# A decoder trunk on one core: the prologue reordered by feature tiles

**Profiler page.** The page is one execution under the profiler, slowest core; times in us unless marked ns, Lnnn a source line. Parts: engine busy times, 40 slices in busy tenths (PEclk is TensorE's granted clock), DMA queues, the critical chain, the costliest instruction groups (busy, mean ns, idle before and its releaser), DMA issues.

```text
span 2942.6 us, 33026 instructions
## 1 busy us (share of the span) xinstructions
PE 2886.6 (98%) x12756; PEld 2322.4 (79%) x12756; DVE 1820.0 (62%) x2252; ACT 1043.3 (35%) x1340; POOL 339.8 (12%) x486
## 2 busy tenths in 40 slices
PE   7999999999999999999999999999999999999999
PEld 5778888777777888888888787876766888888887
DVE  6666557655547877686856354245454887768673
ACT  5112133322324333333335344334244433333331
POOL 1000000100002000111111001122121200011110
PEclk8999999999999999999999999999999999999999
DMA  6557556663222444654412324455352244475441
GB/s 237 172 200 252 190 176 224 227 225 119 77 71 92 156 152 158 227 209 165 144 43 100 115 77 143 143 129 118 87 117 80 97 172 157 148 259 183 136 136 58
DMA packets 186861, 439.48 MB, mean 149 GB/s; under 512 B 12977, under 2 KB 74852, under 8 KB 186724
## 3 DMA queue, kind: packets, MB, share of 16 engines
q0 software_dynamic: 61616, 222.34, 22.8%
q1 hardware_dynamic: 125108, 215.26, 22.0%
HBM read 314.09 MB, written 123.34 MB: 149 GB/s over the span
## 4 chain that ended last, share of the span: by engine, by line
PE 91%; DVE 4%; DMA 2%; ACT 2%; issue 1%; POOL 0%; SPq 0%; DVEq 0%; ACTq 0%; POOLq 0%
PE ps L2559 7%; PE ps L2557 7%; PE ps L2558 7%; PE ps L2721 6%; PE ps L2723 6%; PE ps L2725 6%; PE ps L2853 4%; PE ps L2391 4%; PE ps L2387 4%; PE ps L2390 4%; PE ps L2483 3%; PE ps L2487 3%; PE ps L2486 3%; PE ps L2347 3%; PE ps L2353 3%; PE ps L2350 3%
## 5 line engine op out<-in xcount | busy, mean ns | idle before, releaser
L2721 PE MATMUL ps<-z_hi,w_hi 128*128 128x512 f32 x768 | 298.8, 389 | 0.0
L2723 PE MATMUL ps<-z_lo,w_hi 128*128 128x512 f32 x768 | 298.8, 389 | 0.0
L2725 PE MATMUL ps<-z_hi,w_lo 128*128 128x512 f32 x768 | 298.8, 389 | 0.0
L2557 PE MATMUL ps<-h_hi,w_hi 128*128 128x512 f32 x576 | 224.4, 390 | 0.0
L2559 PE MATMUL ps<-h_hi,w_lo 128*128 128x512 f32 x576 | 224.1, 389 | 0.0
L2558 PE MATMUL ps<-h_lo,w_hi 128*128 128x512 f32 x576 | 224.1, 389 | 0.0
L2387 PE MATMUL ps<-z_hi,w_hi 128*128 128x512 f32 x512 | 203.5, 397 | 0.0
L2391 PE MATMUL ps<-z_hi,w_lo 128*128 128x512 f32 x512 | 199.4, 390 | 0.0
L2390 PE MATMUL ps<-z_lo,w_hi 128*128 128x512 f32 x512 | 199.2, 389 | 0.0
L1516 DVE TENSOR_TENSOR w_lo<-w_raw,w_hi 128x2048 fp32r<-128x2048 f32 x52 | 118.9, 2286 | 112.2 <-ACT w_hi L992 112.2
L1794 DVE SCALAR_TENSOR_TENSOR xT<-ps,ada,xT 128x512 f32<-128x512 f32 x128 | 93.9, 748 | 147.4 <-PE ps L2391 147.4
(11 more groups left out here) (386 smaller groups left out, 6643.5 us busy)
## 6 DMA issues: line engine op xcount, KB each, us to landing
t_s<-misc POOLq DMA_DIRECT2D x28, 1792.0 KB, 6.9
misc<-t_s POOLq DMA_DIRECT2D x98, 512.0 KB, 4.1
misc<-w_ada SPq DMA_DIRECT2D x80, 512.0 KB, 4.8
w_raw<-w_mlp_in SPq DMA_DIRECT2D x32, 1024.0 KB, 5.4
w_raw<-ret_w_in SPq DMA_DIRECT2D x24, 1024.0 KB, 7.9
x_s<-xT SPq DMA_DIRECT2D x12, 1024.0 KB, 6.5
xT<-x_s SPq DMA_DIRECT2D x12, 1024.0 KB, 11.1
a_bufs<-w_mlp_out SPq DMA_DIRECT2D x12, 1024.0 KB, 22.7
```

The costliest lines, as they stand in the source:

```text
L2557: MM(out, hi, b_hi[:, k, :], start=k == 0 and i in (0, 1, 3), stop=False, skip_group_check=True)
L2721: MM(bank[at + m], hi, ring_b(z_hi, slot)[:, cols], start=first and i not in (2, 4, 5), stop=False, skip_group_check=True)
L2723: MM(bank[at + m], hi, ring_b(z_lo, slot)[:, cols], start=False, stop=False, skip_group_check=True)
L2725: mm = MM(bank[at + m], lo, ring_b(z_hi, slot)[:, cols], start=False, stop=last, skip_group_check=True)
```

**Old kernel.**

| what | value |
|---|---|
| time, median of 3 | 2940.03 us |
| time of the profiled execution | 2944.18 us |
| its span | 2942.6 us |
| TensorE busy | 2886.6 us, 98% of the span |
| VectorE busy | 1820.0 us, 62% |
| ScalarE busy | 1043.3 us, 35% |
| mean granted TensorE clock | 0.994 |
| chain that ended last | TensorE 91%, VectorE 4%, DMA 2%, ScalarE 2% |

**Reference program.**

```python
c_act = jax.nn.silu(c)
ada = c_act @ w_ada[layer] + b_ada[layer]                 # (1024) @ (1024 x 6144)
sh1, sc1, g1, sh2, sc2, g2 = jnp.split(ada, 6, axis=-1)
h = rms_norm(x, norm_mix_gain[layer]) * (1 + sc1) + sh1   # 1024 tokens x 1024 features
proj = h @ ret_w_in                                       # 1024 x 6144
q, k = rotary(q, positions), rotary(k, positions)         # sine and cosine of the positions
```

**Change tried.**

- The positions are loaded after x; their angles, sine and cosine are made after h and the second pair's weights, not at the start.
- x is turned token tile by token tile as it lands. ScalarE takes the squares, two tiles' roots at a time (now as 128x2 columns) and every second copy to xT; VectorE makes the other copies and multiplies by the root into `xr`.
- The shift and scale parts of w_ada come in four slabs of 256 columns (both parts, 2 MB). The first is multiplied on TensorE alone, the others in half on TensorE, the rest on VectorE (`part`). Each slab gives shift and scale of two feature tiles, and h of those is made at once, in whole tiles of 1024 tokens: h_hi and the unrounded h on ScalarE, the low part on VectorE.
- TensorE does the first two units with feature tiles outside: both units and both halves of a tile, then the next tile.

```diff
@@ sync
-            sp.wait_ge(stage_dma[5], 16)
-            for n in range(2):
-                sp.dma_start(ada_first[:, 4 * n:4 * n + 4, :],
-                             in_w(w_ada[0])[:, 4 * n:4 * n + 4, 0:D]).then_inc(ada_first_loaded[n], 16)
+            def load_slab(g, w):
+                sp.dma_start(slabs[g][:, w], in_w(w_ada[0])[:, :, w * D + g * 256:w * D + g * 256 + 256])\
+                  .then_inc(slab_loaded[g % 3 + g // 3][w], 16)
+
+            sp.wait_ge(stage_dma[4], 16)
             sp.wait_ge(mean_ready, 1)
             load_pair(0, 0, in_pair(ret_w_in, 0), first=True)
...
+            for g in range(2):
+                load_slab(g, 0)
+                load_slab(g, 1)
+            sp.wait_ge(a_full, 4)
+            sp.wait_ge(sq_ready, 4)
+            load_slab(2, 0)
+            load_slab(2, 1)
...
             load_pair(1, 1, in_pair(ret_w_in, 256), first=True)
+            sp.wait_ge(columns_full, 2)
+            load_slab(3, 0)
+            load_slab(3, 1)
@@ scalar
+            def first_h(k):
+                act.wait_ge(mod_done, k // 2 + 1)
+                if k == 0:
+                    act.wait_ge(xn_ready, 16)
+                scale, shift = mod[:, 0, k:k + 1], ada[:, ADA0 + k:ADA0 + k + 1]
+                nc.scalar.activation(h_hi[:, k, :], xr[:, k, :], ACT.Identity, scale=scale, bias=shift)\
+                  .then_inc(h_hi_done, 2)
+                nc.scalar.activation(xr[:, k, :], xr[:, k, :], ACT.Identity, scale=scale, bias=shift).then_inc(h_made, 1)
+            for j in range(4):
+                x_square(2 * j)
+                x_square(2 * j + 1)
+                x_root(j)
+                act.wait_ge(a_full, 2 * j + 2)
+                nc.scalar.activation(xT[:, :, token_tile(2 * j + 1)], turned(2 * j + 1), ACT.Copy).then_inc(a_free, 2)
+            prep(0, 0, first=True)
+            for k in range(KT):
+                first_h(k)
+            prep(1, 1)
+            evac(A_QK, 0, A_QK % 2, E_QK)
+            evac(A_QK, 1, (A_QK + 1) % 2, E_QK)
             act.wait_ge(angle_ready, 2)
             nc.scalar.activation(sinT[:], sinT[:], ACT.Sin).then_inc(c_trig_done, 1)
             nc.scalar.activation(cosT[:], cosT[:], ACT.Sin, scale=-1.0, bias=float(np.pi / 2)).then_inc(c_trig_done, 1)
...
+            prep(W_QK + 2, 0)
+            evac(A_QK, 2, A_QK % 2, E_QK)
+            evac(A_QK, 3, (A_QK + 1) % 2, E_QK)
@@ vector
+            def part(g, w):
...
+                slab, acc, count = slabs[g][:, w], ada_part[:, w, :], (KT, KT // 2)[w]
+                chain(TS(acc, slab[:, 0, :], c_act[:, 0:1], None, ALU.mult))
+                for kt in range(1, count):
+                    ins = STT(out=acc, in0=slab[:, kt, :], scalar=c_act[:, kt:kt + 1], in1=acc, op0=ALU.mult, op1=ALU.add)
+                    if kt + 1 < count:
+                        chain(ins)
+                ins.then_inc(part_done, 1)
...
+            first_columns(0)
+            prep(0, 0)
+            first_low(0)
+            part(1, 0)
+            first_low(1)
+            part(1, 1)
+            first_columns(1)
+            for g in (2, 3):
+                part(g, 0)
+                first_low(2 * g - 2)
+                part(g, 1)
+                first_low(2 * g - 1)
+                first_columns(g)
+            first_low(6)
+            first_low(7)
+            prep(W_QK + 1, 1)
+
             TWO_PI = 2 * np.pi
...
-            dve.wait_ge(c_trig_done, 1)
-            for k in range(KT):
-                ada_tile(0, k)
-            prep(0, 0)
...
-            normed(0, 0, 8)
-            prep(W_QK + 1, 1)
-            normed(0, 8, 16)
@@ tensor
+                first_slab()
...
+                high(0, (0, 1))
+                low(0, (0, 1))
+                for g in (1, 2, 3):
+                    half_slab(g)
+                    if g > 1:
+                        high(2 * g - 2, (0, 1))
+                        low(2 * g - 2, (0, 1))
+                    high(2 * g - 1, (0, 1))
+                    slab_parts(g)
+                    low(2 * g - 1, (0, 1))
+                for u in range(2):
+                    for k in (6, 7):
+                        high(k, (u,))
+                        m = low(k, (u,))
+                    m.then_inc(a_full, 1)
...
-            in_body(0, W_QK, A_QK, b=0)
+            first_units()
+            for j in (2, 3):
+                in_unit(W_QK + 1, 1, j % 2, A_QK + j, (A_QK + j) % 2)
```

More of the change, by code:

```diff
@@ L119, in build @@
         ((h_hi, h_lo), (rq, rk, rv, rg, rdec, qdec, rs, k_tok, qd), (q1, k1, q2, k2, fv, fog, row_mask), (out_stage,),
-         (ada_first,), (a_bufs,), (_, xa_hi, _, xa_lo)) = region(
+         (x_dump, slab_h, xr), (a_bufs,), (_, xa_hi, _, xa_lo)) = region(
             64 * 1024,
@@ L128, in build @@
             [("out_stage", [P, 8, S], F32)],
-            [("ada_first", [P, 2 * KT, S], F32)],
+            [("x_dump", [P, 4, S], F32), ("slab_h", [P, 2, KT, 2 * P], F32), ("xr", [P, KT, S], F32)],
             [("a_bufs", [P, 4, 8 * HALF], F32)],
@@ L166, in build @@
         x_sums = sb("x_sums", [P, 8])
+        x_rstd = sb("x_rstd", [P, 8])
         f_bias = sb("f_bias", [FOX_HEADS, 1])
@@ L171, in build @@
         rstd = low_tiles[:, 0, :]
-        ada_row = misc[0:1, 4, :]
         rows_a, rows_b = low_tiles[0:112, 1, 0:P], low_tiles[0:67, 1, P:2 * P]
@@ L180, in build @@
         ada_acc = misc[:, 2, :]
-        ada_rest = misc[:, 3, :]
+        ada_part = low_tiles[:, 1, HALF:S].rearrange("p (a n) -> p a n", n=2 * P)
+        slab_m, slab_s = (t[:, 0:4, :].rearrange("p (w a) (b n) -> p w (a b) n", w=2, n=2 * P) for t in (misc, stage))
+        slabs = (slab_h[:], slab_m, slab_s, slab_m)
         y_ret = misc[:, 0:2, :].rearrange("p a (b n) -> p (a b) n", n=HALF)
@@ L204, in build @@
         ada_ps, ada_ps_v, ada_ps_g = bank[6], bank[0], bank[3]
-        first_stat_ps = pair[0]
         def stat_ps(a, hf):
@@ L252, in build @@
         w_loaded = [sem(f"w_loaded{i}") for i in range(2)]
-        ada_first_loaded = [sem(f"ada_first_loaded{i}") for i in range(8)]
-        ada_row_full, ada_row_done, ada_rest_done = sem("ada_row_full"), sem("ada_row_done"), sem("ada_rest_done")
+        slab_loaded = [[sem(f"slab_loaded{n}_{w}") for w in range(2)] for n in range(3)]
+        part_done, columns_full = sem("part_done"), sem("columns_full")
+        x_evacuated, h_made = sem("x_evacuated"), sem("h_made")
         ada_loaded = [sem(f"ada_loaded{i}") for i in range(2)]
@@ L373, in build, with token_tile, turned, norm_ps @@
         squared = misc[:, 0:2, :]
+        def token_tile(t):
+            return slice(t * P, (t + 1) * P)
+        def turned(t):
+            return pair[t % 3].rearrange("p (k n) -> p k n", n=P)
+        def norm_ps(t):
+            return bank[6 + t // 2 % 2][:, t % 2 * P:(t % 2 + 1) * P]
+        def mod_ps(g):
+            return bank[4 + g % 2]
         T_SLOT = 4
-        ADA_PIECES = ((0, 2), (2, 4), (4, 5), (5, 6), (6, 7), (7, 8))
-        ROW_PIECES = 2
+        FIRST_ROOTS = 3
         LAST_OG_ORDER, LAST_OG_FREE = (1, 4, 7, 2, 0, 3, 5, 6), 4
@@ L589, in ada_load @@
             def ada_load(chunk, k, w, col):
-                sp.wait_ge(ada_acc_done, chunk * 8 + (k - 9))
+                if isinstance(chunk, int) and chunk == 2 and k < 2:
+                    sp.wait_ge(columns_full, 4)
+                else:
+                    sp.wait_ge(ada_acc_done, chunk * 8 + (k - 17))
                 sp.dma_start(ada_raw[:, k % 2, :], w[k * P:(k + 1) * P, bass.ds(col, 1024)])\
                   .then_inc(ada_loaded[k % 2], 16)
-            sp.wait_ge(stage_dma[5], 16)
-            for n in range(2):
-                sp.dma_start(ada_first[:, 4 * n:4 * n + 4, :],
-                             in_w(w_ada[0])[:, 4 * n:4 * n + 4, 0:D]).then_inc(ada_first_loaded[n], 16)
+            def load_slab(g, w):
+                sp.dma_start(slabs[g][:, w], in_w(w_ada[0])[:, :, w * D + g * 256:w * D + g * 256 + 256])\
+                  .then_inc(slab_loaded[g % 3 + g // 3][w], 16)
+            sp.wait_ge(stage_dma[4], 16)
             sp.wait_ge(mean_ready, 1)
             load_pair(0, 0, in_pair(ret_w_in, 0), first=True)
[L601 to L605, removed]
+            for g in range(2):
[5 more added lines that the diff above has]
+            load_slab(2, 1)
+            sp.wait_ge(a_full, 7)
+            sp.wait_ge(sq_ready, 7)
             load_pair(1, 1, in_pair(ret_w_in, 256), first=True)
+            sp.wait_ge(columns_full, 2)
+            load_slab(3, 0)
+            load_slab(3, 1)
             def body(p, srcs, chunk, w_a, col_a):
@@ L613, in body @@
                         ada_load(chunk, k, w_a, col_a)
-            with sp.Fori(0, 3) as i:
+            body(W_QK, [in_pair(ret_w_in, 512 + 256 * j) for j in range(2)], 2, w_ada[0], 2048)
+            with sp.Fori(1, 3) as i:
                 body(i * 2 + W_QK, [in_pair(ret_w_in, i * 512 + 512 + 256 * j) for j in range(2)],
@@ L1009, in half_root @@
```

(196 more changed lines are left out.)

4 lines of the change are left out of this document (2 added, 2 removed).

**Predicted.** TensorE, busy 98% of the span, bounds the kernel; about 10 us won at the start are mostly given back through VectorE's chain (82 to 85 us against 84.76), moving the end 0 to 3 us: 2938 us, range 2930 to 2947.

**Effect.** About level: a run takes 0.39% more time than it did.

| | before | after |
|---|---|---|
| time, median of 5 runs each | 2941.77 us (2937.32 to 2945.02) | 2952.25 us (2950.05 to 2955.38) |
| ratio to before, 95% interval | | 1.0039 (1.0025 to 1.0054) |
| span of the profiled execution | 2942.6 us | 2950.7 us |
| first large product starts | 52.97 us | 39.45 us |
| first rotary step starts (in the chain) | 84.76 us | 94.03 us |

A forecast was written before the change was run, and what follows sets the result against it.

The forecast's parts named there:

- this path: VectorE chain after the first units: evacuation, w_hi, w_lo, rotary, modulation of chunk 2; TensorE waits 6.1 us in two waits.
- the price of the angles: On VectorE, behind the h tiles and ahead of the rotary: 8.7 us, plus some 3 of sine and cosine.
- the front that was to pay for them: Kernel start: first large product near 31 us instead of 52.97, h tiles done near 64; about 10 us won.
- TensorE's lead is given back: At the chunk 2 wait: TensorE comes earlier and waits longer; of about 10 us won, the end moves 0 to 3.
- it can begin near 31 us: First large product on TensorE: near 31 us instead of 52.97, x normed while landing, first slab giving two feature tiles.
- the sign: Whole kernel: 2938 us; chances faster by over 0.2% 0.20, within 0.2% 0.62, slower by over 0.2% 0.18.
- the slabs: Three 256-column slabs paced by VectorE: twelve steps of 0.55 us, two low halves of about 1.2, columns; 9 to 10 each.
- the last h tile at 64 us: End of the h tiles on VectorE: three slabs and the last two tiles end near 64 us.
- The terms behind it: From last h tile to rotary: w_hi 1.9, w_lo 2.3, angles 8.7, sine and cosine 3, w_hi 1.9, w_lo 2.3.
- TensorE's first two units near 67 to 70: End of TensorE's first two units: near 67 to 70 us instead of 79.5, so about 10 us won there.
- The way to slower: One-column products between large ones lower the clock; each slab waits 3 to 5 us for TensorE, about 2952 us in all.

**Why the prediction was wrong.**

**The main cause.** The change moved the angles, sine and cosine of the positions from the first microseconds, where VectorE was free, to behind the h tiles, and so onto the path of VectorE that sets the end: last h tile, angles, sine and cosine, w_hi and w_lo of the third pair, rotary, modulation of chunk 2, for which TensorE waits. The rotary starts at 94.03 us instead of 84.76, and TensorE's wait for chunk 2 grows from 3.0 to 11.0 us. The prediction had this path and the price of the angles on it. What failed is the front that was to pay for them: the last h tile was to end near 64 us, and it ended at 76.4, no earlier than in the kernel before (76.0). With the angles alone put back early, in a gap that VectorE has in the changed kernel, it took 2943.55 us, which is 1.0006 (0.9997 to 1.0015) of the kernel before. With the angles alone made late in the old kernel it took 2948.91 us against 2942.19, a ratio of 1.0017 (1.0007 to 1.0027).

**Right in the end, wrong on the way: TensorE's lead is given back.** The prediction said that TensorE would come earlier and wait longer for the modulation of chunk 2, since the chain runs through VectorE there. The first large product came 13.5 us earlier, and the two waits grew from 6.1 to 14.0 us. But the lead was gone before the wait: TensorE came to it at 114.17 us, where it had come at 113.10. The wait grew because VectorE's sum of chunk 2 came 9.0 us later (its last step at 123.84 us against 114.80). That the end hangs on this sum, and not on when TensorE comes to it, held: in the kernels before and after and in three variants of them the time from there to the end was 2826 to 2828 us, while TensorE came to the wait between 108.3 and 114.2 us.

**Wrong: "it can begin near 31 us".** This step failed, and the sign with it. It counted with the data and the norm of x, which were ready by 24.3 us, named no price for the first slab's columns, and left too little for them. Those are 64 instructions with one column each, and they took 13.78 us, 215 ns each, at a granted clock of 0.50; in the kernel before, sixteen such took 1.95 us, 122 ns each, at a granted clock of 1.00, so that an estimate from those two rows is 7.8 us at that pace. Even so the first large product would have come near 33.5 us (an estimate: 22.94, where these instructions begin, plus 7.8, plus the 2.7 from their end to the first large product), so the clock is the larger part of the miss and not all of it. The first large product came at 39.45 us. With three quarters of this slab's products moved to VectorE, which was waiting, it came at 33.85, and the kernel took 2946.43 us, 5.8 us less than the changed one.

**Right in size, in part by luck: the slabs.** Nine to ten microseconds were said for each of the three, as VectorE's own work; they took 30.2 us together (39.45 to 69.65). Of these, 5.0 us are VectorE's waits for columns (0.85, 0.97 and 3.20), so that its own work was about 8.4 us a slab. VectorE's 256-column steps took 0.52 us (3.61 for seven), with 0.55 estimated.

**Wrong by the addition: the last h tile at 64 us.** It came at 76.4: 8.4 us late from the first product, the rest from the last two tiles, 6.8 us from the last columns to the last low half, where the addition left about 3 (64 less 31 and three times 10). There ScalarE set the pace, with two passes over each tile (four of 1.2 us, 70.41 to 75.06); the prediction had priced VectorE alone. The terms behind it were a little high (20 us said, 17.6 measured from the last h tile to the rotary): the second pair's w_hi began 1.4 us before the last low half ended, and sine and cosine took 2.0 us and not 3, since the sine's table was loaded while the angles were made. 76.4 plus 17.6 is the 94.03; the prediction had 82 to 85. Of the 17.6 the angles, sine and cosine are the larger part, 10.7 us; the second pair's w_lo, which the old kernel made between its halves of h, is 2.8. The start of the rotary was the right place to look at, and a front that ran 12 us late turned the small gain there into a loss of 9.3 us.

**"TensorE's first two units near 67 to 70".** They were done at about 80.6 us, where they had been done at 79.5. The slabs and the last two tiles set their pace, and the early start bought nothing even before the chain.

**The way to slower.** It was named with its time, about 2952 us, and put down to the lower clock in the products between the slabs, which would make each slab wait 3 to 5 us. That the time came out so is luck: these waits were 0.85, 0.97 and 3.20 us, 5.0 together, the longest behind a stretch at the lower level (0.50 from 61 to 67 us). The clock was low in the first slab above all. By the rates of 215 and 122 ns its share there is 6.0 us (64 times 93 ns), an estimate. The run in which the first slab was shared gained 5.8 us, but by fewer one-column products and not by the clock, which was 0.50 there too; so it does not measure this share. And with the angles early the kernel was as fast as before (1.0006), with the first slab at 0.50 as ever.

Either half of the loss can be taken away by itself, 8.7 us by early angles and 5.8 by a faster first slab, and the two do not add up to the 10.5: with the angles early the rotary starts right behind the units' last evacuation, as it did before the change, and the slow front costs nothing that could be measured.

Not tried: angles early and the first slab shared together, and another order of rotary and chunk 2 on VectorE.

**What to carry to other kernels.**

Work that is moved out of the start does not vanish: look where it lands, and whether the engine there already carries the chain that a later wait hangs on. An earlier start of the busiest engine is worth something only if the next thing it waits for comes earlier too; sum that other engine's program up to the wait first. A long wait of the busiest engine tells how far it is ahead of what it waits for, not what the time will be: here it was longer (11.5 against 11.0 us) in the changed kernel with its first slab shared, which was 5.8 us faster than the changed kernel as it is.

**What the runs showed of the hardware.**

TensorE's clock stayed at its lower level through work that the profile counts as fully busy: in the kernel after, 62 one-column instructions and 62 weight loads in 13 us, busy 13.00 us, granted clock 0.50. Before them the granted clock was 1.00 from 5 to 21 us and 0.97 from 21 to 23, with two idle times of 1.9 and 1.2 us, up to 21.03 and 22.94 us. Behind the 512-column products that followed, the same one-column instruction took 115 ns in place of 215 (sixteen in 1.84 us from 44.11 us on, granted clock 1.00 from 44 to 46). Products of 512 columns took 0.43 us from start to start at first, 0.23 from 46 to 58 us, when the clock had risen, and 0.43 again from 61 to 67, at 0.50. The Trainium skill ("TensorE: Matmul & The Clock Gate", What's actually happening) says that the engine's clock is throttled by default and that activity releases it. By these rows it rose behind 512-column products and not in 13 us of one-column products; a throttled default is not seen, since the profile gives 1.00 from the start, where TensorE was idle until 5.41 us.

Transfers in packets of about 1 KB moved slower than a mix with longer ones. From 21 to 39 us, with the DMA engines busy throughout, these are the packets of the kernel before (1151 of its 2650 packets are under 2 KB, the others about 4 KB each), then of the kernel after:

```profile
DMA packets 2650, 7.20 MB, mean 400 GB/s; under 512 B 127, under 2 KB 1151, under 8 KB 2649
```

```profile
DMA packets 6215, 6.28 MB, mean 349 GB/s; under 512 B 96, under 2 KB 6214, under 8 KB 6214
```

The Trainium skill ("DMA: Bandwidth & Descriptors", Specifications) gives 512 B as the least size for line rate; here packets of 1 KB reached 349 GB/s where a mix with longer ones reached 400. Whether the length alone makes the difference was not tried. It did not decide the measured time: behind the first slab VectorE waited for columns and for ScalarE, and not for a later slab's transfer.
